# Attention: four buffers for the transposed probabilities, and each pair's value product one head later

### Which function is being tuned?

```python
def _attention(q, k, v, scale):
    s = jnp.einsum('bqhgd,bkhd->bhgqk', q, k).astype(jnp.float32) * scale
    p = jax.nn.softmax(s, axis=-1).astype(v.dtype)
    return jnp.einsum('bhgqk,bkhd->bqhgd', p, v)
...
    yC = _blocked_attention(qC, jnp.concatenate([kC_c, kC], axis=1), jnp.concatenate([vC_c, vC], axis=1), C_SCALE)
    yD = _blocked_attention(qD, jnp.concatenate([kD_c, kD], axis=1), jnp.concatenate([vD_c, vD], axis=1), D_SCALE)
    yA = _chunk_sgu(a_u, a_v, sgu_v_gain, sgu_w, sgu_b)
    yB = _short_conv(b_b, b_c, b_x, conv_w)
    x = x + gate1 * _merge_groups((yA, yB, yC, yD), g_group_out, w_out)
```

### What does the change do?

`PT` becomes four buffers, each of two halves of 384 columns; the two added ones lie in the memory of layer weights (`wqb`, `wsT`, `wkvb`) that attention doesn't read. A pair's value product, the copy of its result, its output transpose and its scaling each come one step later (odd steps for the product and ACT's copy, even ones for the transpose and the scaling). The late query work and layer 0's modulation pieces move by one step too. The last but one pair's output steps come behind the loop.

```diff
--- before.py
+++ after.py
@@ -170,7 +170,7 @@
 
 
 
-    LATE = {6: ("gqa", -2), 8: ("mla", -2), 10: ("gqa", -1), 12: ("mla", -1), 14: ("conv", 0)}
+    LATE = {7: ("gqa", -2), 9: ("mla", -2), 11: ("gqa", -1), 13: ("mla", -1), 15: ("conv", 0)}
     SQUARES_AT = [16, 17, 18, 19]
     NORM_AT = [24, 25, 26, 27]
 
@@ -247,7 +247,9 @@
         gSq, gMix = SC[2][:, 0:256], SC[2][:, 256:512]
 
         PB = [SC[0], SC[1]]
-        PT = [SC[2], SC[3]]
+        wqbf = wqb[:, :, :].rearrange("p k n -> p (k n)")
+        PT = [(v[:, 0:384], v[:, 384:768]) for v in (SC[2], SC[3], wqbf)]
+        PT += [(wsT[:, :, :].rearrange("p h n -> p (h n)")[:, 0:384], wkvb[:, 0:384])]
 
 
         qC = [yn[:, 512:768], yn[:, 768:1024]]
@@ -1066,11 +1068,12 @@
                     w, nk = w0 + k, keys(t)
                     if k + 1 < nw:
                         exp(k + 1)
-                    if k % 2 == 0 and k >= 2:
+                    if k % 2 and k >= 3:
                         out_evac(w // 2 - 1)
                     act.wait_ge(p_tp, w + 1)
-                    act.wait_ge(o_ps, w // 2)
-                    copy(PT[w % 2][:, nk // 2:nk], bank(5)[:, 0:nk // 2]).then_inc(p_eva, 1)
+                    if w >= 4:
+                        act.wait_ge(o_ps, w // 2 - 1)
+                    copy(PT[w % 4][1][:, 0:nk // 2], bank(5)[:, 0:nk // 2]).then_inc(p_eva, 1)
                     if k in LATE:
                         what, x_ = LATE[k]
                         if what == "gqa":
@@ -1080,7 +1083,7 @@
                             copy(ycv[:, :], bank(7)).then_inc(yb_ok, 2)
                     if k in SQUARES_AT:
                         merge_square(tl[0], SQUARES_AT.index(k))
-                    if l == 0 and k % 2:
+                    if l == 0 and k % 2 == 0:
                         m = k // 2
                         act.wait_ge(mod_u, 12 + m + 1)
                         if m:
@@ -1432,14 +1435,16 @@
                     if k + 1 < nw:
                         row_max(k + 1)
                     dve.wait_ge(p_tp, w + 1)
-                    dve.wait_ge(o_ps, w // 2)
-                    dve.tensor_copy(PT[w % 2][:, 0:nk // 2], bank(4)[:, 0:nk // 2]).then_inc(p_evd, 1)
-                    if k % 2 and k >= 3:
-                        pair_out(w // 2 - 1)
+                    if w >= 4:
+                        dve.wait_ge(o_ps, w // 2 - 1)
+                    dve.tensor_copy(PT[w % 4][0][:, 0:nk // 2], bank(4)[:, 0:nk // 2]).then_inc(p_evd, 1)
+                    if k % 2 == 0 and k >= 4:
+                        pair_out(w // 2 - 2)
                     if k in LATE and LATE[k][0] == "mla":
                         q_mla_evac(tl[n + LATE[k][1]], bank(7))
                     if k in NORM_AT:
                         merge_norm(tl[0], NORM_AT.index(k))
+                pair_out((w0 + nw) // 2 - 2)
                 merge_evac(tl[0])
                 pair_out((w0 + nw) // 2 - 1)
 
@@ -1948,10 +1953,12 @@
                     if p:
                         pe.wait_ge(ot_sb, p)
                     for k in range(nk // P):
+                        hf, c = divmod(k, nk // P // 2)
                         for a in range(2):
+                            probs = PT[(2 * p + a) % 4][hf]
                             vv = vC[:, k, (u + a) // 2 * HD:((u + a) // 2 + 1) * HD] if u < HEADS \
                                 else vD[:, k, (u + a - HEADS) * HD:(u + a - HEADS + 1) * HD]
-                            last = mm(bank(6)[a * HD:(a + 1) * HD, 0:P], vv, PT[a][:, k * P:(k + 1) * P], k == 0, k == nk // P - 1)
+                            last = mm(bank(6)[a * HD:(a + 1) * HD, 0:P], vv, probs[:, c * P:(c + 1) * P], k == 0, k == nk // P - 1)
                     last.then_inc(o_ps, 1)
 
                 def out_tp(p):
@@ -1984,12 +1991,12 @@
                     w, nk = w0 + k, keys(t)
                     if k + 1 < nw:
                         scores(k + 1)
-                    if k % 2 == 0 and k >= 2:
+                    if k % 2 and k >= 3:
                         if l == 0:
-                            pe.wait_ge(mod_sb, 12 + k // 2)
-                            pe.wait_ge(mod_cols, 12 + k // 2 - 1)
+                            pe.wait_ge(mod_sb, 12 + k // 2 + 1)
+                            pe.wait_ge(mod_cols, 12 + k // 2)
                         values(w // 2 - 1)
-                    if k % 2 and k >= 3:
+                    if k % 2 == 0 and k >= 4:
                         if late == "gqa":
                             pe.wait_ge(q_tpa, g0 + n + LATE[k - 1][1] + 1)
                         elif late == "mla":
@@ -1997,7 +2004,7 @@
                         elif late == "conv":
                             pe.wait_ge(yb_ok, g0 + 2)
                         late = None
-                        out_tp(w // 2 - 1)
+                        out_tp(w // 2 - 2)
                     if k in LATE:
                         late, x_ = LATE[k]
                         pe.wait_ge(o_ok, w // 2 - 1)
@@ -2019,10 +2026,11 @@
                         hf, c = divmod(j, nk // P // 2)
                         last = tp(bank(4 + hf)[:, c * P:(c + 1) * P], PB[w % 2][:, j * P:(j + 1) * P])
                     last.then_inc(p_tp, 1)
-                    if l == 0 and k % 2:
+                    if l == 0 and k % 2 == 0:
                         if k // 2:
                             mod1_columns(k // 2 - 1)
                         mod1_rows(k // 2)
+                out_tp((w0 + nw) // 2 - 2)
                 merge_tp(tl[0])
                 if l == 0:
                     pe.wait_ge(mod_sb, 12 + len(HALVES))
```

### What does the profiler show before the change?

One profiled execution on the slowest core, in us unless ns is written; L12 is line 12 of the kernel. 1 busy time (PEld: TensorE's weight loads), 2 busy tenths in 40 slices (PEclk: granted clock), 3 DMA queues, 4 the chain that ended last, 5 costly groups with the idle time before them and its releaser, 6 DMA issues.

```text
span 1590.5 us, 16295 instructions
## 1 busy us (share of the span) xinstructions
PE 1332.0 (84%) x5828; PEld 733.4 (46%) x5828; DVE 489.3 (31%) x1102; ACT 373.7 (23%) x977; POOL 211.6 (13%) x389
## 2 busy tenths in 40 slices
PE   3788999999999991999986468799899964999971
PEld 1444545556665551444442234345566542444430
DVE  0241133334543443111110464123555450111113
ACT  1330012255553210111110132011554210111111
POOL 0142013410000102000000234115200001000001
PEclk8799999999999985999998689899999976999996
DMA  8798441264415134699976483000600136899864
GB/s 303 218 392 291 144 174 53 96 248 160 160 54 186 66 117 177 231 369 363 352 252 231 166 273 120 0 0 0 238 1 1 53 106 226 316 362 375 283 247 171
DMA packets 142313, 301.29 MB, mean 189 GB/s; under 512 B 10842, under 2 KB 33316, under 8 KB 142244
## 3 DMA queue, kind: packets, MB, share of 16 engines
q1 hardware_dynamic: 136484, 279.40, 49.6%
q0 software_dynamic: 5760, 20.97, 3.5%
HBM read 240.06 MB, written 60.29 MB: 189 GB/s over the span
## 4 chain that ended last, share of the span: by engine, by line
PE 73%; DMA 7%; issue 6%; DVE 5%; ACT 3%; POOL 3%; SPq 3%; DVEq 0%; ACTq 0%; POOLq 0%
PE ps L1647 64%; PE ps L1650 9%; DMA weights<-in_w_expert_up 2%; DMA y_sorted<-h_transposed 1%; DMA x_tile<-x_mid 1%; POOL h_sorted L840 1%; DVE scratch L1204 1%; DMA weights<-in_w_expert_down 1%; DMA weights<-y_sorted,positions 1%; DMA h_sorted<-h_transposed,positions 1%; SPq L538 1%; DMA weights<-in_w_mod 1%; POOL small L738 0%; DVE weights L1241 0%; SPq L544 0%
## 5 line engine op out<-in xcount | busy, mean ns | idle before, releaser
L1647 PE MATMUL ps<-weights,keys_values 128*128 128x512 f32 x752 | 342.0, 609 | 22.4 <-DMA weights<-in_w_expert_up 14.3
L1647 PEld LDWEIGHTS ps<-weights,keys_values 128*128 128x128 f32 x752 | 145.2, 195 | 202.7 <-issue 196.2
L1647 PE MATMUL ps<-weights,h_transposed 128*128 128x512 f32 (+1 forms) x512 | 220.2, 586 | 8.9 <-DVE h_transposed L1207 8.9
L1647 PEld LDWEIGHTS ps<-weights,h_transposed 128*128 128x128 f32 x512 | 100.7, 200 | 117.4 <-issue 106.4
L1647 PE MATMUL ps<-weights,scratch 128*128 128x512 f32 x296 | 133.9, 595 | 5.8 <-ACT scratch L857 5.8
L1204 DVE TENSOR_TENSOR scratch<-scratch,ps 128x256 f32<-128x256 f32 (+1 forms) x43 | 19.0, 445 | 378.9 <-ACT scratch L1144 221.6
L1647 PE MATMUL ps<-h_transposed,weights 128*128 128x512 f32 (+1 forms) x288 | 109.8, 541 | 9.3 <-DVE y_conv L1204 7.6
L1650 PE MATMUL ps<-constants,scratch 128*128 128x128 f32 (+2 forms) x552 | 88.6, 283 | 31.2 <-DMA scratch<-in_c_ctx 13.5
L1650 PEld LDWEIGHTS ps<-constants,scratch 128*128 128x128 f32 (+2 forms) x552 | 63.5, 141 | 68.1 <-issue 42.3
L857 ACT ACTIVATE keys_values<-ps 128x512 f32<-128x512 f32 (+3 forms) x89 | 44.0, 494 | 199.1 <-PE ps L1650 174.3
L761 POOL DMA_INDIRECT weights<-y_sorted,positions x20 | 23.5, 1173 | 505.0 <-SPq L703 500.0
(11 more groups left out here) (182 smaller groups left out, 1350.7 us busy)
## 6 DMA issues: line engine op xcount, KB each, us to landing
weights<-in_w_expert_up SPq DMA_DIRECT2D x37, 2048.0 KB, 12.3
weights<-in_w_mod SPq DMA_DIRECT2D x24, 2048.0 KB, 8.2
weights<-in_w_expert_down SPq DMA_DIRECT2D x37, 1024.0 KB, 7.3
keys_values<-h_sorted SPq DMA_DIRECT2D x37, 512.0 KB, 7.3
y_sorted<-h_transposed SPq DMA_DIRECT2D x37, 512.0 KB, 7.2
h_sorted<-scratch SPq DMA_DIRECT2D x7, 2048.0 KB, 18.2
weights<-in_w_out SPq DMA_DIRECT2D x4, 2048.0 KB, 7.9
weights<-in_w_in SPq DMA_DIRECT2D x6, 1024.0 KB, 11.8
```

What stands on the lines that cost most here:

```text
L1647: return pe.matmul(out, lhsT, rhs, start=start, stop=stop)
```

### How fast was the old version?

| | |
|---|---|
| Time, median of 3 runs | 1604.34 us (1600.49 to 1605.02) |
| Profiled execution's own time | 1592.27 us |
| Span of its trace | 1590.5 us |
| TensorE (PE) busy | 1332.0 us, 84% |
| VectorE (DVE) busy | 489.3 us, 31% |
| ScalarE (ACT) busy | 373.7 us, 23% |
| GpSimd (POOL) busy | 211.6 us, 13% |
| TensorE in the chain that ended last | 73% |

### What was expected?

The prediction took TensorE to bound the kernel where the change acts. Second-layer waits of 6.0 + 3.5 us, less about 1.5 us, gave 8 us saved and nothing from the first layer: 1596.5 us, between 1592 and 1602.

### What happened to the run time?

Run time went down by 0.73%.

The changed kernel took 1590.26 us (median of 4 runs, 1586.58 to 1592.42) where the kernel before took 1603.41 us (4 runs): a ratio of 0.9927, interval 0.9904 to 0.9949, which is 8 to 15 us less. The forecast was 1596.5 us, with a range down to 1592.0.

What follows compares the result with a forecast made beforehand.

Steps and rivals of the forecast that it cites:

- what bounds, and the wait in layer 1: Where the change acts, TensorE's unreordered stream bounds; before value products it idles 0.75 us (grouped-query) or 0.44 us (latent attention).
- 6.0 + 3.5 - 1.5 = 8 us for layer 1: Second layer's gain: 8 grouped-query pairs x 0.75, plus 8 latent-attention pairs x 0.44, less about 1.5 us.
- The 1.5 us taken off: Second layer: deduction for steps with late query work, where waits on VectorE stay, and the extra output step at the end.
- no new wait in the second layer: VectorE's and ScalarE's work per pair, about 3.5 us each, stays under the 4.8 us or so TensorE keeps.
- The strongest way to the other side: ScalarE's row causes 0.4 us waits before transposes; second layer's gain lost, first layer pays 10 us: 1614 us; slower given 0.05.
- The first layer should give nothing: First layer's attention: modulation work of 1.07 and 0.51 us already separates transposes from value product, so no gap, no gain.

### Why the time fell by more than was forecast

**Main cause.** Two things made the kernel faster, where the forecast had only one, of 8 us. The larger is the one forecast: in layer 1 each value product of TensorE waited for ScalarE's copy of the transposed probabilities, which ScalarE made only after the next head's exponential. One head later the copy is long done, and layer 1's attention goes from 100.4 to 92.1 us, 8.3 us less, the same in each trace of the new order against each of the old. With the new order in layer 1 alone the kernel gained 9.6 us (6.2 to 13.1). The second wasn't foreseen: by moving its first modulation piece from step 1 to step 0, the change keeps TensorE at the full clock (1.00, 2.4 GHz) at the start of layer 0's attention, where the order of before falls to 0.50 (1.2 GHz) for 7 to 20 us. Moving that single piece in the kernel before gained 5.9 us (3.7 to 8.2).

**Right: what bounds, and the wait in layer 1.** The prediction took TensorE's stream for the bound and read gaps of 0.75 us (grouped-query) and 0.44 us (latent attention) before the value products. All are gone. Over the second layer the 15 such gaps of the kernel before add up to 7.9 us. The stage got shorter by 8.3: TensorE's idle time in it fell by 7.3 us (11.2 to 3.9), as 0.9 us of it only moved (below), and its busy time by 1.0 us. That the copy was the cause was argued from its end at 1198.21 and the product's start at 1198.31; it is shown by the kernel of before in which ScalarE only makes its copy ahead of the exponential: no gap, 91.5 us for layer 1, and 7.8 us (4.8 to 10.7) less in all. The profile's label for the gap, "issue", named no engine.

**Right in sum, loose in its parts: 6.0 + 3.5 - 1.5 = 8 us for layer 1.** Of the 15 gaps (the last pair has none) eight stood behind latent-attention scores, seven of them of 0.44 or 0.45 us and one of 0.27; only seven, not eight, stood behind grouped-query scores, three of 0.75 us, one of 0.86 and three of 0.46 to 0.49. The short ones stood in the steps with late work or right behind them. The 1.5 us taken off made up for them and for the missing gap, but not for the reason given: it was taken off for waits that stay and for an extra step at the end, and neither was part of the 9.5 us. That the sum fitted was luck. The gaps of the late query work (0.22, 0.40 and 0.22 us before output transposes) are there before and after alike.

**Right but for the ends: no new wait in the second layer.** The strongest way to the other side, a wait of 0.4 us in each pair for ScalarE's row of exponential and copies, at 1614 us, didn't come: a grouped-query pair now takes 4.9 us of TensorE's time, about what the prediction left it (4.8), and VectorE and ScalarE had room in that for their 3.5 us each. The start kept its wait: 0.86 us before the first value product became 0.91 us before the third head's transposes. Near the end a wait of 0.32 us for ScalarE's copy stands before the last transposes, in place of one of 0.59 us for VectorE's.

**Wrong: "The first layer should give nothing".** This step failed. It looked only for waits before value products and found none, which was nearly right (before some products of context tokens TensorE waits 0.18 to 0.23 us for the modulation rows, with both orders): at equal full clock the new order costs layer 0 even 0.9 us (149.8 against 148.9 us with the old order and the early piece), mostly because the last but one value product now waits for ScalarE's copy of the last modulation piece:

```profile
477.11 1.53 PE L1652 MATMUL ps<-scratch,keys_values 128*64 128x128 f32 x24 [0.93 <-ACT modulation_rows L859]
```

What it left out is the clock. The prediction said of the modulation pieces that they move by one head and keep their distance to the value product; that their first one lands right behind two idle spells of TensorE (0.70 and 0.75 us) wasn't looked at. With the piece there the clock stays at 1.00, in four of four traces; without it the clock fell in four of four, and the same work ran at half speed until it was back. Three traces with the old order took 151.4, 156.8 and 156.9 us for layer 0, the three with the new order 149.8 each. The mean gain is thus 5.2 us, near the 5.0 us that the moved piece alone leaves (5.9 less 0.9), and 8.3 + 5.2 = 13.5 us, which the bounds of 8 to 15 and of 8.0 to 13.8 us around two measurements hold. The trace of before had the hint in it: one modulation piece of 1.94 us at 332.38, beside others of 1.07 us. It stands ahead of the stretch, 336 to 520 us, in which the text before the prediction places layer 0's attention; by the trace that attention starts at 328.85.

The Trainium skill, "TensorE: Matmul & The Clock Gate", section "A second HAM failure mode: psum-queue depth-cycling", says that short idles between groups of matmuls can make the clock swing between its two levels. The traces here agree in that idle spells of 0.70 and 0.75 us stood before each of the four falls at the start of layer 0's attention; the same spells stood before the four starts without a fall. The Trainium skill, on the same page, section "What's actually happening", has the activity sampled on a window that runs free of the kernel, so that the same instructions can meet it at another point. Whether that is why the fall lasted about 7 us in one trace of the old order and about 20 us in two others, no run here shows; it began 2.7 us after the first scores in the short one and 3.1 us after them in the long ones.

**Scatter.** The two first traces were 5.7 us apart and the medians 13.1. The kernel before's profiled execution, at 1592.27 us, lay 8 us below the fastest of the timed runs of that comparison. It had the shortest fall, with 5.5 us less in layer 0's attention than the two other traces of the old order; it also reached the first scores at 328.85 us, where the other seven traces took 331.2 to 335.5, and took 642.3 us between the attentions, where they took 644.0 to 646.9. The five traces with four buffers took 333.0 to 335.5 us to the first scores, the three with two buffers 328.9 to 332.5: whether that is scatter or a cost of the change isn't shown. As the only execution seen ahead of the change it made the clock's share look small.

**Open.** The change in layer 0 alone measured 2.1 us (up to 4.6), less than the 5.2 us that the stage times of the traces give; why is not known. The changed kernel with its first modulation piece one step back had the fall and 3.9 us more in layer 0's attention, but its gain of 9.8 us (7.7 to 11.8) isn't clearly below that of the change (10.9, 8.0 to 13.8). The clock was seen in one execution of each kernel and two of the changed one, not in the timed ones. Why the same order falls for 7 us once and 20 us twice is open. Nor was it tried whether other work than a modulation piece, put into the idle spells, keeps the clock as well.

### What carries over to other kernels?

Before buying distance with buffers, look at the order on the engine that feeds the wait: a short copy that another engine needs soon goes ahead of a long exponential that is needed later; here that alone made layer 1 slightly shorter than the change did. When steps move, look at what TensorE does right behind each idle spell, at its granted clock there and at equal instructions with two durations; a stage without waits can still gain or lose by its clock. Add up stage times over several traces before trusting one profiled execution for an effect of half a per cent.

### What did the runs show of the hardware?

- Idle spells of 0.70 and 0.75 us, about 1 us of matmuls between them, stood ahead of each fall of the granted clock from 1.00 to 0.50, which began 0.9 to 1.3 us after the second spell ended, with TensorE busy without a break by then. It stayed there 7 to 20 us, though TensorE was busy throughout (18.00 of 18.00 us in one stretch).
- A modulation piece of 16 matmuls (1.07 us) right behind the first transposes, in place of 0.7 us of scores and the next transposes, went with a clock of 1.00 in all four traces that had it there (three kernels); moving this piece alone turned the fall off in one order and on in the other.
- At half clock the 16 matmuls of a piece took 1.94 instead of 1.07 us, the scores of 64 rows x 256 columns 1.22 instead of 0.70.
